# Forgetting-attention pipeline inside a two-block transformer kernel: look-ahead of one unit with two transpose banks, instead of look-ahead of two with one

**Profile.** How to read it: one execution, slowest core, us unless ns; L and a number is a source line. 1 busy time by engine, 2 the same in 40 slices (tenths; PEclk the granted TensorE clock), 3 DMA queues, 4 the chain that set the end, 5 groups by cost and what they waited for, 6 DMA issues and landing times.

```text
span 3430.9 us, 50060 instructions
## 1 busy us (share of the span) xinstructions
PE 3323.2 (97%) x18511; PEld 2707.1 (79%) x18511; DVE 1903.7 (55%) x3709; ACT 1251.6 (36%) x1622; POOL 131.7 (4%) x54
## 2 busy tenths in 40 slices
PE   8999999999799999989999999999999999999998
PEld 6676877878577788878878888888887788888886
DVE  4466446442565533342344999988884444444443
ACT  3333233322455333342333333444553333333332
POOL 0000000000000000000000445000000000000000
PEclk9999999999899999999999999999999999999999
DMA  3110013323222222213332444555556655555542
GB/s 135 58 44 2 4 49 98 98 92 98 74 67 73 80 74 73 73 62 98 94 100 80 146 144 141 158 179 183 184 183 220 209 192 194 196 196 193 192 146 80
DMA packets 146028, 408.31 MB, mean 119 GB/s; under 512 B 11224, under 2 KB 43992, under 8 KB 143584
## 3 DMA queue, kind: packets, MB, share of 16 engines
q1 hardware_dynamic: 73520, 265.85, 25.5%
q10 hardware_dynamic: 72368, 140.68, 11.3%
HBM read 337.28 MB, written 69.21 MB: 118 GB/s over the span
## 4 chain that ended last, share of the span: by engine, by line
PE 85%; DVE 11%; ACT 2%; issue 1%; ACTq 1%; DMA 1%; DVEq 0%; SPq 0%
PE bank L333 24%; PE bank L335 23%; PE bank L334 23%; PE bank L929 2%; PE bank L429 2%; PE bank L927 2%; PE bank L362 1%; PE bank L863 1%; ACT arena L970 1%; DVE arena L1961 1%; DVE arena L1924 1%; DVE arena L1925 1%; DVE arena L1927 1%; DVE arena L1959 1%; DVE arena L1926 1%
## 5 line engine op out<-in xcount | busy, mean ns | idle before, releaser
L333 PE MATMUL bank<-xs,ring_hi 128*128 128x512 f32 x2488 | 998.1, 401 | 38.3 <-DVE xs L1454 11.8
L335 PE MATMUL bank<-xs,ring_lo 128*128 128x512 f32 x2488 | 974.3, 392 | 0.0
L334 PE MATMUL bank<-xs,ring_hi 128*128 128x512 f32 x2488 | 973.7, 391 | 0.0
L970 ACT ACTIVATE ring_hi<-ring 128x1024 fp32r<-128x1024 f32 x503 | 531.6, 1059 | 660.8 <-DMA ring<-weights 427.0
L970 ACT ACTIVATE arena<-bank 128x512 f32<-128x512 f32 (+4 forms) x584 | 392.0, 705 | 1013.5 <-PE bank L335 727.4
L1488 DVE TENSOR_TENSOR ring_lo<-ring,ring_hi 128x1024 fp32r<-128x1024 f32 x246 | 299.9, 1224 | 566.0 <-ACT ring_hi L970 564.9
L333 PEld LDWEIGHTS bank<-xs,ring_hi 128*128 128x128 f32 x2488 | 470.4, 189 | 149.8 <-issue 27.0
L335 PEld LDWEIGHTS bank<-xs,ring_lo 128*128 128x128 f32 x2488 | 469.8, 189 | 101.6
L334 PEld LDWEIGHTS bank<-xs,ring_hi 128*128 128x128 f32 x2488 | 471.0, 189 | 99.9 <-issue 5.5
L1974 DVE TENSOR_TENSOR ring_lo<-ring,ring_hi 128x1024 fp32r<-128x1024 f32 x206 | 252.3, 1225 | 385.7 <-ACT ring_hi L970 385.7
L333 PE MATMUL bank<-gw,ring_hi 128*128 128x512 f32 x1024 | 398.5, 389 | 0.7 <-ACT arena L970 0.7
(11 more groups left out here) (279 smaller groups left out, 3391.2 us busy)
## 6 DMA issues: line engine op xcount, KB each, us to landing
ring<-weights SPq DMA_DIRECT2D x503, 512.0 KB, 3.6
hidden<-arena ACTq DMA_DIRECT2D x128, 256.0 KB, 4.1
gates<-arena ACTq DMA_DIRECT2D x16, 2048.0 KB, 6.7
arena<-hidden ACTq DMA_DIRECT2D x16, 2048.0 KB, 10.4
arena<-gates ACTq DMA_DIRECT2D x16, 2048.0 KB, 17.2
xres<-x_t ACTq DMA_DIRECT2D x4, 512.0 KB, 6.8
out_t<-arena SPq DMA_DIRECT2D x4, 512.0 KB, 3.0
arena<-ret_decay ACTq DMA_DIRECT2D x1, 1024.0 KB, 5.6
```

Source lines behind the costliest of these rows:

```text
L333: pe.matmul(out_, wh, x[0], start=start, stop=False, skip_group_check=True)
L334: pe.matmul(out_, wh, x[1], start=False, stop=False, skip_group_check=True)
L335: return pe.matmul(out_, wl, x[0], start=False, stop=stop, skip_group_check=True)
L970: return act.activation(out_, in_, f, **kw)
```

**Timings so far.**

| | before |
|---|---|
| time, median of 3 runs | 3432.69 us (3430.17 to 3435.37) |
| time of the profiled execution | 3432.69 us |
| span of the profiled execution | 3430.9 us |
| mean granted TensorE clock | 0.987 |
| PE busy | 3323.2 us (97%) |
| DVE busy | 1903.7 us (55%) |
| ACT busy | 1251.6 us (36%) |
| the 32 attention units | from about 120 to 296 us of the span |

**Computes.**

```python
def forgetting_attention(q, k, v, f_logit, f_bias):
    ...
    log_f = jax.nn.log_sigmoid(f_logit.astype(jnp.float32) + f_bias.astype(jnp.float32))
    c = jnp.cumsum(jnp.transpose(log_f, (0, 2, 1)), axis=-1)
    scale = D ** -0.5
    for i in range(T // Q_BLOCK):
        q0, q1 = i * Q_BLOCK, (i + 1) * Q_BLOCK
        s = jnp.einsum('bhqd,bhkd->bhqk', q[:, :, q0:q1], k[:, :, :q1]).astype(jnp.float32) * scale
        s = s + c[:, :, q0:q1, None] - c[:, :, None, :q1]
        mask = jnp.arange(q1)[None, :] <= (q0 + jnp.arange(Q_BLOCK))[:, None]
        s = jnp.where(mask, s, -jnp.inf)
        p = jax.nn.softmax(s, axis=-1).astype(v.dtype)
        outs.append(jnp.einsum('bhqk,bhkd->bhqd', p, v[:, :, :q1]))
```

**Patch.** The score banks go from three to two (4 and 5), the probability tiles from three to two, and the transposes from one bank to two (6 and 7). The scores, maximum and exponentials of a unit are issued one unit ahead of its transposes on all three engines, no longer two, and the normalisation on VectorE moves from one unit ahead to its own iteration. The waits follow. No arithmetic is added or taken away.

```diff
--- before.py
+++ after.py
@@ -263,7 +263,7 @@
         HS = [[42, 41, 40, 43, 44, 45, 46, 47], [70, 49, 48, 71, 72, 73, 74, 50]]
         ORW = 66
         SMALL, SELT = 72, 70
-        PT0, PR, SB = 66, (68, 69, 72), (4, 5, 7)
+        PT0, PR0 = 66, 68
 
         NORM = [(60, 65, None), (66, 68, 69), (66, 68, 16), (16, 18, 19), (16, 18, 19), (16, 18, 19), (32, 34, 35)]
         SUMS = [4, 4, 4, 4, 4, 4, 0]
@@ -436,14 +436,14 @@
                 h, t = units[u]
                 m, e = h // 2, h % 2
                 n = (t + 1) * P
-                b = bank[SB[u % 3]]
-                if u < 3:
+                b = bank[4 + u % 2]
+                if u < 2:
                     pe.wait_ge(vt_out, TT)
                 if u == 0:
                     pe.wait_ge(fc_ready, 1)
-                if u >= 3:
-                    pe.wait_ge(fexp, u - 2)
-                    pe.wait_ge(fmax, u - 2)
+                if u >= 2:
+                    pe.wait_ge(fexp, u - 1)
+                    pe.wait_ge(fmax, u - 1)
                 rows = slice(e * HD, (e + 1) * HD)
                 pe.matmul(b[:, 0:n], tile(Q0 + m)[rows, t * P:(t + 1) * P], tile(K0 + m)[rows, 0:n],
                           start=True, stop=False, skip_group_check=True)
@@ -456,7 +456,7 @@
             def fox_out(u):
                 h, t = units[u]
                 m, e = h // 2, h % 2
-                bt = bank[6]
+                bt = bank[6 + u % 2]
                 if u == 0:
                     pe.wait_ge(rw_act, 15)
                 if u < N_RW - 2:
@@ -467,10 +467,10 @@
                 if u > N_RW - 2 and u % 8:
                     keep_clock(2 + (m + 1) % 2, 1)
                 pe.wait_ge(fnorm, u + 1)
-                if u:
-                    pe.wait_ge(ft_out, u)
+                if u >= 2:
+                    pe.wait_ge(ft_out, u - 1)
                 for s in range(t + 1):
-                    tr = pe.transpose(bt[:, s * P:(s + 1) * P], tile(PR[u % 3])[:, s * P:(s + 1) * P], cc("ident"))
+                    tr = pe.transpose(bt[:, s * P:(s + 1) * P], tile(PR0 + u % 2)[:, s * P:(s + 1) * P], cc("ident"))
                 tr.then_inc(ft_ready, 1)
                 if u < N_RW - 2:
                     rw_quarter(4 * u + 2)
@@ -520,10 +520,9 @@
                     pe.matmul(bank[1][:, :], cc("bones"), tile(RKR), start=True, stop=True).then_inc(rw_pe, 1)
 
             fox_scores(0)
-            fox_scores(1)
             for u in range(len(units)):
-                if u + 2 < len(units):
-                    fox_scores(u + 2)
+                if u + 1 < len(units):
+                    fox_scores(u + 1)
                 if u:
                     fox_values(u - 1)
                 fox_out(u)
@@ -1054,9 +1053,9 @@
                 h, t = units[u]
                 n = (t + 1) * P
                 act.wait_ge(fmax, u + 1)
-                if u >= 3:
-                    act.wait_ge(ft_ready, u - 2)
-                A(tile(PR[u % 3])[:, 0:n], bank[SB[u % 3]][:, 0:n], ACT.Exp, scale=0.125, bias=stat[:, 32 + u:33 + u],
+                if u >= 2:
+                    act.wait_ge(ft_ready, u - 1)
+                A(tile(PR0 + u % 2)[:, 0:n], bank[4 + u % 2][:, 0:n], ACT.Exp, scale=0.125, bias=stat[:, 32 + u:33 + u],
                   accum_out=stat[:, 64 + u % 32:65 + u % 32]).then_inc(fexp, 1)
 
             def fox_copy(u):
@@ -1065,7 +1064,7 @@
                 act.wait_ge(ft_ready, u + 1)
                 if u >= 2:
                     act.wait_ge(fo_ready, u - 1)
-                A(tile(PT0 + u % 2)[:, 0:n], bank[6][:, 0:n], ACT.Copy).then_inc(ft_out, 1)
+                A(tile(PT0 + u % 2)[:, 0:n], bank[6 + u % 2][:, 0:n], ACT.Copy).then_inc(ft_out, 1)
 
             def pair_copy(m):
                 act.wait_ge(fo_ready, 8 * (m + 1))
@@ -1093,10 +1092,9 @@
                     A(dch[:, 0, m * NCH:(m + 1) * NCH], ch(tile(EL[3]))[:, :, MID], ACT.Exp, scale=-E_HALF).then_inc(exp_ready, 1)
 
             fox_exp(0)
-            fox_exp(1)
             for u in range(len(units)):
-                if u + 2 < len(units):
-                    fox_exp(u + 2)
+                if u + 1 < len(units):
+                    fox_exp(u + 1)
                 if u and u % 8 == 0:
                     pair_copy(u // 8 - 1)
                 fox_copy(u)
@@ -1554,14 +1552,14 @@
             def fox_max(u):
                 n = (units[u][1] + 1) * P
                 ve.wait_ge(fs_ready, u + 1)
-                st(ve.tensor_reduce(stat[:, u:u + 1], bank[SB[u % 3]][:, 0:n], AX.X, ALU.max))
+                st(ve.tensor_reduce(stat[:, u:u + 1], bank[4 + u % 2][:, 0:n], AX.X, ALU.max))
                 TSM(stat[:, 32 + u:33 + u], stat[:, u:u + 1], -0.125, None, ALU.mult).then_inc(fmax, 1)
 
             def fox_norm(u):
                 n = (units[u][1] + 1) * P
                 ve.wait_ge(fexp, u + 1)
                 st(ve.reciprocal(stat[:, u:u + 1], stat[:, 64 + u:65 + u]))
-                TSM(tile(PR[u % 3])[:, 0:n], tile(PR[u % 3])[:, 0:n], stat[:, u:u + 1], None, ALU.mult).then_inc(fnorm, 1)
+                TSM(tile(PR0 + u % 2)[:, 0:n], tile(PR0 + u % 2)[:, 0:n], stat[:, u:u + 1], None, ALU.mult).then_inc(fnorm, 1)
 
             shift(N_FOX, 1)
             dense(N_FOX + 3)
@@ -1615,13 +1613,10 @@
                     TTN(tile(BON + m), bank[1][:, :], V, ALU.mult).then_inc(rw_dve, 1)
 
             fox_max(0)
-            fox_max(1)
-            fox_norm(0)
             for u in range(len(units)):
-                if u + 2 < len(units):
-                    fox_max(u + 2)
                 if u + 1 < len(units):
-                    fox_norm(u + 1)
+                    fox_max(u + 1)
+                fox_norm(u)
                 rw_prepare(u)
             ve.wait_ge(rw_dve, 8)
             ve.wait_ge(fo_out, NPAIR)
```

**Estimate beforehand.** Attention from unit 16 was taken as VectorE-bound with TensorE close behind, units 0 to 15 as TensorE-bound. Loop stalls 6.4 us, units 12 to 15 about 2.5 and tail about 1 gave about +10 us: 3443 us, range 3435 to 3454.

**After the run.** The kernel now needs 0.74% more time.

| | before | after |
|---|---|---|
| time, median | 3431.43 us (3425.98 to 3435.37) | 3461.03 us (3458.37 to 3464.61) |
| ratio | | 1.0074, 95% interval 1.0061 to 1.0085 |
| median of 23 recorded executions of each | 3430.46 us | 3456.13 us |
| time of the profiled execution | 3432.69 us | 3453.43 us |
| span of the profiled execution | 3430.9 us | 3451.6 us |

The account below looks back on a forecast made before the run.

Parts of the forecast that it names:

- a loop of transposes, preparation and scores: Units with t = 1: 3.5 us against 1.92 us of DVE work stalls DVE 1.6 us per group, 6.4 us in all.
- TensorE's clock is full behind 243 us: Units from 16 on, 243.3 to 288.4 us: VectorE bounds (43.29 of 45.10 us), PE close behind (43.65); stalls priced from there.
- gaps that hold the clock low: Opposite direction to the spared low clock: gaps on PE could hold the clock low for longer; no size given.
- units 12 to 15 would cost 2.5 us: Units 12 to 15, PE-bound: PE waits for DVE; a quarter to a third of 2.2 us a unit shows, about 2.5 us.
- about 1 us of the tail would show: End of attention: last normalisation stands behind one more DVE preparation, of which about 1 us shows.
- the strongest way to no loss: Between 228 and 243.3 us, another PE rhythm spares the low clock: up to 5 us back, near 3438 us; faster 0.05.

**Why the prediction was wrong.**

**The main cause of the 29.6 us** is that TensorE, which idles ahead of its transposes because VectorE normalises too late, falls to half its clock again and again, and that each microsecond at half clock makes the stage about a third of a microsecond longer. A unit is one of the 32 pieces of attention, t + 1 blocks of 128 keys long. VectorE's order became maximum of unit u+1, normalisation of unit u, preparation of unit u; and TensorE makes the scores of unit u+1 only behind the transposes of unit u-1. So each normalisation waits for scores that wait for the normalisation before. Moving only the normalisation to this place, in the kernel before with its three score banks and look-ahead of two, gave 3460.8 us against 3430.5, the whole loss. Putting it ahead of the maximum in the changed kernel gave 3437.2 us. Extra filler matmuls (whose results nobody reads) in TensorE's gaps, with all waits left as they were, held the clock and gave 3437.4 us.

**That the kernel gets slower, by a loop of transposes, preparation and scores against VectorE's preparation: right, in mechanism and in size.** The prediction put the stall at 1.6 us once in each group of four units. With the clock held, VectorE waits 1.62 or 1.63 us once in each group, and each group takes 15.1 us instead of 13.5. The changed kernel has one group that ran at full clock throughout, from 262.9 to 278.0 us, and it is 1.6 us longer as well.

**That TensorE's clock is full behind 243 us and stays so: wrong, and this is the step that failed.** The prediction's sum was worked out at full clock; gaps that hold the clock low were named as a possibility in one sentence, without a time, and the range ended at 3454 us. In the changed kernel TensorE was at the lower of its two levels (granted 0.50, that is 1.2 of 2.4 GHz) for about 61 us between 216 and 320 us, in four stretches, against about 10 us before (in each stage, its length times twice what the mean clock lacks to 1). The groups with a fall took 20.0 and 19.8 us, 4.7 to 4.9 us more than the one without. With the clock held by fillers the time was 23.7 us lower, or 18.8 by all 23 executions of the changed kernel; what stays against the kernel before, 6 to 8 us, is the loop and its tail. The profiled executions give the split by place: the stage lost 6.5 + 1.6 + 6.2 + 8.4 us in its four groups, less 1.6 us by which it reached unit 16 earlier, 21.1 us in all. Of the 22.7 us in the groups, 8.5 are there with the clock held too (the loop and the tail), and 14.2 came with the falls. So the clock is the larger part by either account, but how much larger differs between executions.

**What the low clock costs, with the loop and without.** VectorE's own preparation in a unit with t = 1 takes 1.9 us, but the chain that it should cover is made of matmuls: the first step of the full-width scores took 2.07 us at the low clock and 1.12 at the full one. So VectorE's wait in these units is 1.6 us at full clock and 3.9 to 4.3 us in the falls. This does not show that the loop makes a low clock dearer. In the changed kernel the three groups with a fall were at half clock for 13.7, 13.7 and 14.4 us and took 4.9, 4.7 and 4.6 us longer than with the clock held, about a third of the low time each. In the kernel before with its fillers left out, which has no loop, two groups at half clock for 12.6 and 11.3 us took 3.3 and 3.9 us longer. That kernel took 3434.6 us (ratio 1.0012, 0.9993 to 1.0031, too close to tell from no change): in its trace it had 24 us of low clock behind 243 us, against 44 in the changed kernel.

**What brings the falls.** Each of the four in the changed kernel came within about 2 us of a gap of TensorE ahead of its transposes (1.77 us at 220.8, 0.93 us at 245.8 and at 280.9, 0.80 us at 300.8). A gap of 0.79 us ahead of 266.7 us brought none, and with the normalisation ahead of the maximum gaps of 0.52, 0.79 and 0.53 us brought none either, so a single gap does not decide it:

```profile
266.72 0.44 PE L473 MATMUL bank<-cst,arena 128*128 128x128 f32 x2 [0.79 <-DVE arena L1562]
301.62 0.55 PE L473 MATMUL bank<-cst,arena 128*128 128x128 f32 x2 [0.80 <-DVE arena L1562]
```

Filling only the gaps of the units with t = 1 moved the idle time to the units with t = 2 (0.56 us), left three falls, and gave 3446.9 us; filling those too left one, before 236 us. The Trainium skill (TensorE: Matmul & The Clock Gate, section "A second HAM failure mode: psum-queue depth-cycling") tells of a kernel whose TensorE idles briefly but often between groups of matmuls and whose clock swings between its two rates. The late falls here agree: gaps under 1 us, the clock at 0.50 and 1.00 in turn, and none of these falls once the gaps are filled. But not every fall has a gap ahead of it. In the kernel before the clock fell at 231.4 us, and in the one with more fillers at 228.9 us, right behind 3.6 us in which TensorE made 32 matmuls of only two columns each, with no idle time recorded; first before, then with more fillers:

```profile
227.75 3.63 PE L495 MATMUL bank<-cst,arena 128*128 128x2 f32 x32
```

```profile
224.87 3.63 PE L495 MATMUL bank<-cst,arena 128*128 128x2 f32 x32
```

Without fillers in the kernel before, the fall at 283.1 us had no recorded idle time of TensorE in the 5 us ahead of it. What exactly decides when a fall comes stays open, and fillers placed elsewhere than in the gaps were not run.

**That units 12 to 15 would cost 2.5 us, as TensorE waits there for VectorE: not seen in the sum.** TensorE did wait, for 1.77 us in unit 13. The changed kernel reached unit 16 1.6 us earlier than the kernel before. TensorE came to the sums of unit 13 5.0 us earlier (222.8 against 227.8 us), and its profile also lacks a low-clock stretch that stood at 122 to 129 us; it gave 3.4 us back until unit 16. A low stretch at that place is there in some of the kernels and not in others, in lengths from 3 to 7 us, so this is not shown to be an effect of the change that can be relied on.

**That about 1 us of the tail would show: somewhat small.** With the clock held, the last group and tail took 13.7 us instead of 10.0; less the loop's 1.6 us this leaves 2.1 us.

**That the strongest way to no loss would be a spared low clock between 228 and 243 us: the other way round.** That stretch came earlier and was longer, about 17 us instead of 10.

**What to carry to other kernels.**

Before a softmax pipeline's look-ahead is shortened, write down each engine's order and look for a step that waits behind work of the next unit which itself waits for this step: here the order of two calls on VectorE was worth 19 to 30 us, and the score bank and the unit of look-ahead that were given up cost about 7. Where TensorE's slack is taken up by fillers, treat every new idle microsecond ahead of a matmul as a risk to the clock, price the stage at half clock as well (here each microsecond of it cost about a third), and widen the range to that side. A cheap test of such a loss is to fill the new gaps and change nothing else.

**What the runs showed of the hardware.**

The granted clock of one kernel varies from execution to execution, and the time goes with it: over 23 recorded executions of the changed kernel it lay between 0.977 with 3464.6 us and 0.982 with 3451.2 us (correlation -0.92). Adding work to TensorE made the kernel faster: with 42 more matmuls it took 23.7 us less (18.8 by all 23 executions). Filler matmuls of 128x512 (f32) came about 0.22 us apart; three more of them left 0.23 us of a 0.93 us gap. The clock fell with no idle time of TensorE recorded as well, behind 3.6 us of matmuls two columns wide.
